# The second block behind its delta rule on 1024 tokens instead of 1040, in tiles of 128 rows

## The diff under test

The z and gate tiles, the output of the delta rule, the Fourier units, the second merge, the output product, the router and the experts now hold the 1024 rows behind the meta rows, in two pieces of 512 columns and in 8 tiles of 128 rows. The queries are no longer normalised for the meta rows (zeros stand there), so their sums have two pieces and those of the keys three. Inside the third tile of a head the sums stand at other places (`cuts`). The tokens' weights stay in SBUF instead of passing through DRAM.

```diff
+OUT_TILES = SEQ // P
-N_OV = 2 * LEN // (BT + 1)
+N_OV = -(-(2 * SEQ // (BT + 1)) // 2) * 2
...
 class Stretch:
+        self.rows = slice(start, sum(stream.pcs[-1]))
+        if start:
+            self.pcs = [(start + a, m) for a, m in pieces(self.rows.stop - start)]
...
-    def product(self, pe, i, u, width=P, between=None, begun=0):
+    def product(self, pe, i, u, width=P, between=None, begun=0, cuts=None):
...
                 for k in range(KT):
                     last = self.step(pe, i, u, width, n, k)
-            if between and n < len(self.pcs) - 1:
+                    if cuts and (n, k) in cuts:
+                        between(cuts.index((n, k)))
+            if between and not cuts and n < len(self.pcs) - 1:
                 between(n)
...
-        act.dma_start(self.dst[self.column_of(i, u, width), :], self.o_sb[:width, s, :]).then_inc(self.stored[s], 16)
+        act.dma_start(self.dst[self.column_of(i, u, width), self.rows], self.o_sb[:width, s, self.rows]).then_inc(self.stored[s], 16)
...
 def heads_qkv(...):
-        pcs = pieces(N)
+        pcs = ([(N_META + a, w) for a, w in pieces(SEQ)], pieces(N))
+        of = (slice(N_META, N), slice(0, N), slice(0, N))
...
-        sums = [(q, c) for q in range(2) for c in range(len(pcs))]
+        sums = [(q, c) for q in range(2) for c in range(len(pcs[q]))]
...
-                    tiles.product(t, g, TPH * u + TPH - 1, between=lambda c: head_sums((2 * c + 2, 2 * c + 3)))
+                    tiles.product(t, g, TPH * u + TPH - 1, between=lambda c: head_sums(range(2 * c + 2, min(2 * c + 4, len(sums)))),
+                                  cuts=((0, 5), (1, 2)))
...
 def delta_scan(...):
-        pcs = pieces(N)
+        LIVE = SEQ
+        pcs = pieces(LIVE)
...
+            v.memset(qT[:, :, 0:N_META], 0.0).then_inc(q_zero, 1)
...
 def expert_blocks(...):
-        R, NT = ROWS, NCH
+        R, NT = P, OUT_TILES
...
-            sp.dma_start(weight_d.rearrange("(t r) j -> r t j", r=R), wt[:, :, :]).then_inc(wt_st, 16)
...
-            sp.dma_start(o_wt[:, :, :], by_tile(weight_d)).then_inc(norm_ld, 16)
...
 def build(...):
-                  stream.stretch(head_turns, (Z_AT, HEADS // head_turns), (GF_AT, 2 * KT // head_turns)), opening)
+                  stream.stretch(head_turns, (Z_AT, HEADS // head_turns), (GF_AT, 2 * KT // head_turns), start=N_META), opening)
...
-        gate_merge_out(nc, "mix2", LEN, ROWS, [(t["w_fourier_2"][0], yfT), (t["w_delta_2"][0], ydT)],
-                       [p2T[GF_AT:GF_AT + D, :], p2T[GF_AT + D:, :]], t["w_out_2"][0], None, resid, resid2, c["neghalf"],
+        gate_merge_out(nc, "mix2", SEQ, P, [(t["w_fourier_2"][0], yfT[:, live]), (t["w_delta_2"][0], ydT[:, live])],
+                       [p2T[GF_AT:GF_AT + D, live], p2T[GF_AT + D:, live]], t["w_out_2"][0], None, resid[live, :], resid2, c["neghalf"],
```

More of the change, by code:

```diff
@@ L77 @@
 N_BLK = N_FIX + 36
-MAX_OV = -(-LEN // BT) - 1
+MAX_OV = -(-SEQ // BT) - 1
 CODE = 2048
-assert N_FIX % TURN == 0 and N_BLK % TURN == 0 and N_OV % 2 == 0 and N_BLK - N_FIX >= N_OV and LEN < CODE
+assert N_FIX % TURN == 0 and N_BLK % TURN == 0 and N_OV % 2 == 0 and N_BLK - N_FIX >= N_OV and SEQ < CODE
 VACANT = 1 << 20
@@ L210, in __init__, with stretch @@
         self.next = 0
-    def stretch(self, turns, *ranges):
-        return Stretch(self, turns, *ranges)
+    def stretch(self, turns, *ranges, start=0):
+        return Stretch(self, turns, *ranges, start=start)
     def wait_stored(self, eng, tile):
@@ L232, with __init__ @@
 class Stretch:
-    def __init__(self, stream, turns, *ranges):
+    def __init__(self, stream, turns, *ranges, start=0):
         self.stream, self.turns = stream, turns
         self.h_hi, self.h_lo, self.w, self.dst, self.pcs = stream.h_hi, stream.h_lo, stream.w, stream.dst, stream.pcs
+        self.rows = slice(start, sum(stream.pcs[-1]))
+        if start:
+            self.pcs = [(start + a, m) for a, m in pieces(self.rows.stop - start)]
         self.w_sb, self.w_hi, self.w_lo, self.o_sb = stream.w_sb, stream.w_hi, stream.w_lo, stream.o_sb
@@ L1866, in gate_merge_out @@
             hnT = wb[:, :, :, 0:rows]
-            LG_AT = 4 * rows
+            LG_AT = 4 * rows if 4 * rows + N_LOG <= 512 else 0
             r_ssq = st.sb("r_ssq", [P, 2])
@@ L2674, in _ @@
                         ac.wait(v, h, "root", q)
-                        dv.step(v.scalar_tensor_tensor(o[:, q, :], s[:, q, :], float(DK) ** -0.5 if q == 0 else 1.0, rn[:, q, :],
+                        dv.step(v.scalar_tensor_tensor(o[:, q, of[q]], s[:, q, of[q]], float(DK) ** -0.5 if q == 0 else 1.0, rn[:, q, of[q]],
                                                        ALU.mult, ALU.mult), "out", q)
@@ L2694, in head_sums @@
                             gp.wait(t, h, "low", q)
-                            a, w = pcs[c]
+                            a, w = pcs[q][c]
                             t.matmul(bank[:, j % 2, 0:w], ones_r[:, :], sq_hi[:, q, a:a + w], start=True, stop=False)
@@ L2702, in _ @@
                     head_sums((0, 1))
-                    tiles.product(t, g, TPH * u + TPH - 1, between=lambda c: head_sums((2 * c + 2, 2 * c + 3)))
-                    assert len(sums) == 2 * len(pcs) == 6
+                    tiles.product(t, g, TPH * u + TPH - 1, between=lambda c: head_sums(range(2 * c + 2, min(2 * c + 4, len(sums)))),
+                                  cuts=((0, 5), (1, 2)))
+                    assert 4 < len(sums) <= 6
         @block.gpsimd
@@ L2731, in roots @@
                 for q in range(2):
-                    ac.wait(a_, h, "ln", q, len(pcs) - 1)
-                    ac.step(a_.activation(rn[:, q, :], rn[:, q, :], ACT.Exp, scale=-0.5), "root", q)
+                    ac.wait(a_, h, "ln", q, len(pcs[q]) - 1)
+                    ac.step(a_.activation(rn[:, q, of[q]], rn[:, q, of[q]], ACT.Exp, scale=-0.5), "root", q)
             def silu(h, q):
@@ L2749, in store @@
                     dv.wait(a_, h, "out", q)
-                    a_.dma_start(dst[ds(row, P), :], o[:, q, :]).then_inc(stored, 16)
+                    a_.dma_start(dst[ds(row, P), of[q]], o[:, q, of[q]]).then_inc(stored, 16)
             with a_.Fori(0, HEADS // PER) as g:
@@ L3148, in placed @@
             return nc.alloc_sbuf_tensor_at(f"dlt_{name}_sb", [P, *shape], dt, offset=at)
-        f_at = behind_qk - 2 * 4 * N
-        f_raw, f_hi, f_lo = (placed(f"first_{n}", f_at + m * 4 * FK * N, [FK, N], dt)
+        f_at = behind_qk - 2 * 4 * LIVE
+        f_raw, f_hi, f_lo = (placed(f"first_{n}", f_at + m * 4 * FK * LIVE, [FK, LIVE], dt)
                              for m, (n, dt) in enumerate((("raw", F32), ("hi", F32R), ("lo", F32R))))
@@ L3155, in delta_scan @@
                                 for m, (n, dt) in enumerate((("raw", F32), ("hi", F32R), ("lo", F32R))))
-        gate = placed("unit_gate", w_at + 3 * 4 * 2 * FK * P, [3, N])
-        assert f_at + 3 * 4 * FK * N <= behind_p - 4 * NCH * R * 2 and behind_vtok <= MERGED_AT and MERGED_AT + 4 * KT * N <= behind_qk - 2 * 2 * 4 * NCH * R
+        gate = placed("unit_gate", w_at + 3 * 4 * 2 * FK * P, [3, LIVE])
+        assert f_at + 3 * 4 * FK * LIVE <= behind_p - 4 * NCH * R * 2 and behind_vtok <= MERGED_AT and MERGED_AT + 4 * KT * LIVE <= behind_qk - 2 * 2 * 4 * NCH * R
         fy_ld = st.sems("first_branch_loaded", FK)
@@ L3183, in delta_scan @@
         nt_zero = st.sem("nt_zeroed")
+        q_zero = st.sem("meta_queries_zeroed")
         k_ld = st.sems("k_and_q_loaded", 3)
@@ L3358, in load_k @@
                     sp.wait_ge(k_ld[h % 3], 32 * (h // 3) + 16)
-                sp.dma_start(qT[:, h % 3, :], qT_d[h * P:(h + 1) * P, :]).then_inc(k_ld[h % 3], 16)
+                sp.dma_start(qT[:, h % 3, N_META:], qT_d[h * P:(h + 1) * P, N_META:]).then_inc(k_ld[h % 3], 16)
             def load_z(h):
@@ L3363, in load_z @@
                     sp.wait_ge(stored, 16 * h)
-                sp.dma_start(zT[:, :], p2T[Z_AT + h * P:Z_AT + (h + 1) * P, :]).then_inc(z_ld, 16)
+                sp.dma_start(zT[:, N_META:], p2T[Z_AT + h * P:Z_AT + (h + 1) * P, N_META:]).then_inc(z_ld, 16)
             def store_y(h):
                 vd.wait(sp, h, "y", NG - 1)
-                sp.dma_start(ydT[h * P:(h + 1) * P, :], zT[:, :]).then_inc(stored, 16)
+                sp.dma_start(ydT[h * P:(h + 1) * P, N_META:], zT[:, N_META:]).then_inc(stored, 16)
             load_v(0)
@@ L3401, in _ @@
             for k in range(N_RAW):
-                sp.dma_start(next_raw[:, k, :], ydT[k * P:(k + 1) * P, :]).then_inc(next_ld, 16)
+                sp.dma_start(next_raw[:, k, :], ydT[k * P:(k + 1) * P, N_META:]).then_inc(next_ld, 16)
             store_y(H - 1)
@@ L3411, in _ @@
             t.wait_ge(cst, 80)
+            t.wait_ge(q_zero, 1)
             def prepare(h):
@@ L3767, in finish @@
                     a, w = GROUPS[g][0] * R, GROUPS[g][1] * R
```

(62 more changed lines are left out.)

7 lines of the change are left out of this document (1 added, 6 removed).

## The computation

```python
def second_block(x, meta_tokens, ...):
    h = jnp.concatenate([meta, x], axis=1)                  # 16 + 1024 rows
    h = h + hybrid_mixer(h, ...)
    h = h + hierarchical_moe(h, ...)
    return rms_norm_2(h, final_norm_g)[:, N_META:]

def hybrid_mixer(h, ...):
    f_in, qkv, z, ab, gate_f, gate_d = jnp.split(rms_norm_2(h, norm_g) @ w_in, points, axis=-1)
    y_f = real(fft2(groups of f_in over tokens and channels)) @ w_fourier
    q, k, v = split(silu(depthwise_conv_centred(qkv, conv_w)))
    o = gated_delta(l2_normalize(q) * HEAD_DK ** -0.5, l2_normalize(k), v, forward) + the same backward
    y_d = (rms_norm_2(o, out_norm_g) * silu(z)) @ w_delta
    return (sigmoid(gate_f) * y_f + sigmoid(gate_d) * y_d) @ w_out

def hierarchical_moe(h, ...):        # every token by itself: 64 experts, two chosen in the best of 8 groups
    ...
```

## The kernel as it stood

| | before |
|---|---|
| median of 3 runs | 3389.45 us (3388.34 to 3392.17) |
| span of the profiled execution | 3395.3 us |
| TensorE (PE) busy | 3110.9 us, 92% |
| VectorE (DVE) busy | 1640.1 us, 48% |
| ScalarE (ACT) busy | 919.0 us, 27% |
| GpSimd (POOL) busy | 609.5 us, 18% |
| HBM read, written | 451.92 MB, 140.50 MB |

### Profiler output for the unedited kernel

How to read it: one execution, slowest core, us unless ns; L and a number is a source line. 1 busy time by engine, 2 the same in 40 slices (tenths; PEclk the granted TensorE clock), 3 DMA queues, 4 the chain that set the end, 5 groups by cost and what they waited for, 6 DMA issues and landing times. The chain is left out here.

```text
span 3395.3 us, 80730 instructions
## 1 busy us (share of the span) xinstructions
PE 3110.9 (92%) x33974; PEld 2563.1 (75%) x33974; DVE 1640.1 (48%) x2995; ACT 919.0 (27%) x1922; POOL 609.5 (18%) x699
## 2 busy tenths in 40 slices
PE   8999999999979989999999879999998997999893
PEld 6877777777757779999899868888888875554441
DVE  3136657444446553221598756666554454221114
ACT  2022221222243131111255444444432111111111
POOL 1000000011100010000132354445431002222221
PEclk9999999999989989999999989999998997999996
DMA  4334459233256343233454521111035438999997
GB/s 132 98 121 160 157 187 299 90 90 89 63 210 212 98 136 117 89 99 94 148 173 162 171 69 50 58 46 58 29 138 169 145 101 357 418 419 416 411 414 284
DMA packets 312632, 575.29 MB, mean 169 GB/s; under 512 B 57521, under 2 KB 222234, under 8 KB 285606
## 3 DMA queue, kind: packets, MB, share of 16 engines
q1 hardware_dynamic: 257369, 435.70, 36.7%
q10 hardware_dynamic: 43716, 117.92, 9.7%
q0 software_dynamic: 11232, 17.08, 1.4%
HBM read 451.92 MB, written 140.50 MB: 174 GB/s over the span
## 5 line engine op out<-in xcount | busy, mean ns | idle before, releaser
L4476 PE MATMUL ex_bank_ps<-ex_opening_gate_up_sb,ex_xT_sb 128*64 128x256 f32 x2304 | 283.2, 403 | 24.9 <-DMA ex_opening_gate_up_sb<-in_w_up_e 23.5
L278 DVE CAST in_w_hi_sb<-in_w_sb 128x1024 fp32r<-128x1024 f32 x105 | 72.3, 688 | 432.5 <-PE in2n_bank_ps L287 207.6
L4476 PEld LDWEIGHTS ex_bank_ps<-ex_opening_gate_up_sb,ex_xT_sb 128*64 128x64 f32 x2304 | 172.3, 140 | 140.6 <-issue 29.3
L287 PE MATMUL in2n_bank_ps<-in_h_hi_sb,in_w_hi_sb 128*128 128x352 f32 (+3 forms) x696 | 229.0, 329 | 0.2 <-DVE in_h_lo_sb L591 0.2
L287 PE MATMUL in2n_bank_ps<-in_h_lo_sb,in_w_hi_sb 128*128 128x352 f32 (+3 forms) x696 | 224.1, 322 | 0.0
L287 PE MATMUL in2n_bank_ps<-in_h_hi_sb,in_w_lo_sb 128*128 128x352 f32 (+3 forms) x696 | 223.8, 322 | 0.0
L1549 POOL TENSOR_TENSOR scan_nt_and_one_sb<-scan_powers_sb,scan_masks_sb 128x128 f32<-128x128 f32 x80 | 36.8, 460 | 882.4 <-DVE scan_powers_sb L1414 882.4
L287 PE MATMUL qkv_tile_bank_ps<-in_h_hi_sb,in_w_hi_sb 128*128 128x352 f32 (+1 forms) x576 | 186.6, 324 | 8.4 <-DVE in_w_lo_sb L280 5.0
L4727 DVE TENSOR_TENSOR ex_hidden_sb<-ex_silu_g_sb,ex_bank_ps 128x128 f32<-128x128 f32 x72 | 20.7, 288 | 352.2 <-ACT ex_silu_g_sb L4526 333.8
L287 PE MATMUL qkv_tile_bank_ps<-in_h_lo_sb,in_w_hi_sb 128*128 128x352 f32 (+1 forms) x576 | 185.9, 323 | 0.0
L287 PE MATMUL qkv_tile_bank_ps<-in_h_hi_sb,in_w_lo_sb 128*128 128x352 f32 (+1 forms) x576 | 185.7, 322 | 0.0
(11 more groups left out here) (629 smaller groups left out, 8233.9 us busy)
## 6 DMA issues: line engine op xcount, KB each, us to landing
ex_opening_gate_up_sb<-in_w_gate_e SPq DMA_DIRECT2D x64, 1024.0 KB, 21.2
ex_opening_gate_up_sb<-in_w_up_e SPq DMA_DIRECT2D x64, 1024.0 KB, 29.9
in_w_sb<-in_w_in SPq DMA_DIRECT2D x118, 512.0 KB, 4.3
ex_w_down_sb<-in_w_down_e SPq DMA_DIRECT2D x42, 1024.0 KB, 29.6
scr_pT<-in_o_sb ACTq DMA_DIRECT2D x65, 512.0 KB, 3.1
scr_p2T<-in_o_sb ACTq DMA_DIRECT2D x52, 520.0 KB, 3.0
ex_opening_down_sb<-in_w_down_e SPq DMA_DIRECT2D x22, 1024.0 KB, 30.0
qkv_x_sb<-scr_p2T SPq DMA_DIRECT2D x8, 1560.0 KB, 8.1
```

Source lines behind the costliest of these rows:

```text
L278: dve.tensor_copy(self.w_hi[:, s, :, 0:width], w).then_inc(self.w_hi_rdy, 1)
L287: last = pe.matmul(self.psum(s, n)[:width, 0:m], w_[:, s, k, 0:width], h_[:, k, a:a + m], start=(k == 0 and z == 0), stop=(k == KT - 1 and ...
L4476: last = t.matmul(bank[m * BT:(m + 1) * BT, GU_B + b % 2, 0:2 * P], xT[:, s, k, at:at + BT], wgu[ws][:, :, k, m::M], start=(k == 0), stop= ...
```

## A guess before measuring

TensorE was taken to set the time where the change acts, with the experts' weight stream setting the end. Savings of 24+6+3.5+1.7+3 = 38 us gave 3351 us, between 3339 and 3363.

## On the chip

Faster: a run takes 0.9% less time than it did.

The kernel after takes 3362.60 us (median of 4 runs, 3357.49 to 3374.28), the kernel before 3390.81 us beside it (4 runs, 3388.34 to 3399.34). The ratio is 0.991 with an interval of 0.9892 to 0.9928, so about 28 us are gone. The profiled execution after has a span of 3355.3 us, 40.0 less than the profiled one before.

What follows compares the result with a forecast made beforehand.

Steps and rivals of the forecast that it cites:

- the output products: Output product stage: eight tiles instead of ten save 25.8 us, less an estimated 2 for wider transposes and logits, so 24.
- the assignment of tokens: Between the last output tile and the first expert: work on 8 columns instead of 10, an estimated 3 us saved.
- the head stage: z and gate tiles beside the heads: 18 ns for each of 576 triples, 10 us, of which 6 us counted.
- three pieces become two: In the Fourier units: two 512-column matmuls replace three narrower ones, 18 ns for each of 96 triples, 1.7 us saved.
- a wait on the square parts: z and gate tiles: GpSimd's square parts must precede the key sums, leaving about 1 us slack a head; 6 us counted.
- The rival of the prediction: Earlier key sums make TensorE stop in every head for ScalarE and GpSimd, some 6 us each: about 3400 us; slower 0.02.
- The second merge: Merge ahead of the output products: two pieces instead of three save 18 ns for each of 192 triples, 3.5 us.

## Review

### Why the prediction had the direction and missed 10 of the 38 us

It was right that the kernel gets faster and that the output products carry most of it; the time came out at 3362.6 us where 3351 was predicted, 28 us gained where 38 were summed up. That lies inside the stated range by 0.4 us, and partly by luck: of some 13 us that failed to come in the Fourier stretch and in the assignment of tokens, 3 came back in the experts, where nothing was forecast, and 1.6 in the head stage. In the order of the size of the terms:

- **The main cause of the measured gain is that the output products have eight tiles instead of ten.** Predicted: 24 us, at 12.9 us a tile less 2 for wider transposes. From the last product of the second merge to the last output product the trace shows 126.5 us before and 103.6 after, 22.9 less. The two parts of the term were both low: from tile to tile the timeline has 13.25 us before (2746.38 to 2759.64) and 13.83 after (2707.41 to 2721.24), so a tile was worth more, and the wider tiles took back 8 × 0.58 = 4.6 us. A kernel that computed two tiles' output products twice lost that again: the way from the merge to the first expert rose from 144.9 to 167.5 us. TensorE time in this stage passes to the experts one to one.

- **The step that failed most: "three pieces become two" in the Fourier units, put at 1.7 us gained.** The stretch from the loads of the Fourier data to the second merge took 97.2 us before and 102.3 to 107.0, on average 105.4, in the four traces with the new units: 8 us lost, so the term was off by 10. The prediction priced the columns and did not ask where the units stand in TensorE's order. They are issued in half pieces at fixed places around the end of the last head's delta rule, and a half piece grew from 6 products of 157 ns (0.94 us) to 6 of 230 ns (1.38 us), while 48 became 32. Before, 30 of them stood ahead of the last head's first output transposes, 8 between the transposes and 10 behind the last ones. After, the same 30 places are filled, 2 half pieces stand between the transposes, and none is left behind them. So 36 us of Fourier work (38 × 0.94) stood ahead of the last transposes before, and 44 us (32 × 1.38) after. The last store of delta rows left 83 to 88 us after the loads instead of 71.7, and the merge needs that store read back: it starts 19.0 us after it (2567.2 − 2548.2), with TensorE idle. With the Fourier units alone put back to three pieces, the store came after 73.2 us and the merge after 98.4, and that kernel took 3360.01 us (0.9877 of the time before, interval 0.9856 to 0.9897). This shows that the division of the units costs the 8 us. How it does so is shown in part: the 8 us more of work would account for a good half of the 12 to 16 us by which the store came later, and TensorE waits 2.3 to 2.6 us for GpSimd's low parts of a unit's weights, where it waited nothing before; the rest is open. With only 26 of the wide half pieces (36 us again) ahead of the last transposes and 6 behind them, the store came after 77.2 us and the merge after 101.3, so about half was won back. With six fewer inside the recurrence but all 32 ahead of the last transposes the merge came after 102.7 us, no sooner than in the best of the four traces. No placing of the wide half pieces was found that is as short as before.

- **The head stage gained 7.6 us where 6 were predicted, but by other numbers.** The prediction priced a row of products at 472 ns before and 454 after, the second from the products of another stage, and took off 4 us for a wait on the square parts. Both were wrong, in opposite directions. Read from the timeline of this stage between 1680 and 1920 us, the mean step from a product to the next is 161.5 ns at 352 columns and 154.3 at 336 before, and 231.6 at 512 after: 477 ns for a row before (2 × 161.5 + 154.3) and 463 after. (The 472 comes from a window of 40 us, which also counts the records that only reach into it; in 240 us that weighs less.) That makes 14 ns a row over 576 rows, 8 us, not 10, and nearly all of it arrives. The granted clock is 1.00 in both windows, so it has no part in this:

```profile
1680.00:1920.00 240.00, 240.00 (x1511) 1.00 0.53 178
...
1680.00:1920.00 240.00, 240.00 (x1047) 1.00 0.53 179
```

These are the window before and the window after (TensorE busy, records, granted clock, DMA share, GB/s). And no wait came: in the rows below, of the sums of squares after, TensorE waits 0.8 us for GpSimd in the whole stage. The rival of the prediction, 6 us of stopping in every head, did not happen.

Groups by line and form of TensorE in the head stage after (count, busy us, mean ns, idle us before and what ended it):

```profile
L2703 PE MATMUL qkv_bank_ps<-qkv_sq_hi_sb,qkv_ones_r_sb 128*128 128x512 f32 x16 | 6.3, 395 | 0.0
L2704 PE MATMUL qkv_bank_ps<-qkv_sq_lo_sb,qkv_ones_r_sb 128*128 128x512 f32 x16 | 6.3, 393 | 0.0
L2703 PE MATMUL qkv_bank_ps<-qkv_sq_hi_sb,qkv_ones_r_sb 128*128 128x352 f32 x16 | 5.9, 371 | 0.8 <-POOL qkv_sq_lo_sb L2725 0.8
```

- **Dividing rows into two pieces instead of three is worth little.** The head stage with three narrower pieces (344, 344 and 336 columns) took 292.6 us, between 297.3 before and 289.7 (average) after. By this one trace most of the gain comes from the 16 columns left out, not from the number of products; the mean steps say the same (477, 468 and 463 ns a row).

- **The second merge gained 2.2 us** (93.4 to 91.2) instead of 3.5. At the 14 ns a row of the head stage 192 rows are 2.7.

- **The assignment of tokens gained nothing, not 3 us.** From the last output product to the first expert it is 41.0 us before, 41.3 after, and 40.7 to 41.6 in the other traces. This estimate had no row behind it.

- **The experts start sooner and run 2.5 to 3.9 us shorter** in all seven traces of changed kernels (495.7 to 497.1 us against 499.6 in the one trace before), with the same 2304 products of the gate and up weights. This was not predicted. With one trace before, and with 16 rows fewer to hand out to the experts, neither its size nor its cause is settled.

By stage: −7.6 (head stage) + 8.2 (Fourier stretch) − 2.2 (second merge) − 22.9 (output products) + 0.3 (assignment) − 3.1 (experts, mean of seven) = −27.3 us, beside 28 measured. The delta rule itself is left out of this sum; it scatters by 17 us from trace to trace, so that the two numbers come so close is in part chance.

### What to carry to other kernels

Where an engine works in order and filler work stands at fixed places beside a dependent chain, a change of the filler's size is a change of the chain: count how much of it, in us and not in pieces, stands ahead of the last thing that somebody waits for, and how much is left to cover the wait behind it. Price both shapes in the same way, by rows of their own stage and over a long stretch. A stage whose engine is busy all the time gave back its work one to one here, so begin the sum with the work that is left out, not with the work that is divided otherwise.

### What the runs showed of the hardware that was not expected

- At a granted clock of 1.00 (2.4 GHz) the width matters more than the count of products. In the head stage between 1680 and 1920 us the mean step from a product to the next is 161.5 ns at 352 columns and 154.3 at 336 (before), 157.0 at 344 (the kernel with three narrower pieces; its pieces of 336 have 154.3 too) and 231.6 at 512 (after). So a row of 1040 columns in three products takes 477 ns, one of 1024 in three 468, in two 463: one product more costs some 5 ns, and 16 columns some 9. By the rows of two, a column costs about 0.44 ns ((463 − 2 × 5) / 1024). The Trainium skill ("TensorE: Matmul & The Clock Gate", section "Wait — 56ns, not 53.3ns?") gives a start-to-start time of N / 2.4 GHz + about 2.5 ns for a warm array, 215.7 ns for 512 columns. The runs do not agree: a product of 512 columns takes 231.6 ns here, by a dearer column and a larger fixed part.
- In the seven traces of changed kernels, code that is the same in all of them took between 508 and 525 us (the delta rule up to the Fourier loads), more than most of the terms of this prediction. A stage can only be compared by several traces.
